# Hybrid decoder trunk on eight cores: weight splits moved to GpSimd, score products of a head pair joined, other fillers at layer boundaries, another order of the first transfers

## What was changed

GpSimd makes both parts of groups 13 to 16, some of it between the masks of the last pair of stick-breaking heads, and group 12's rest comes one pair earlier. The z products of a pair are issued alternately on the two halves of the rows, in one block. Fillers are bf16 with 512 columns, 8 + 8 + 4 with two waits between. The first x tile comes in two halves behind its index weights, the index weights in four transfers, and VectorE scales the first. The masked logits of the softmax are formed with the opposite sign, so that the minimum is the bias and the negation falls away.

```diff
-POOL_HIS = (G_F0, G_F0 + 1)
+POOL_HIS = (G_F0, G_F0 + 1, G_F0 + 2, G_F0 + 3)
-WARM = 14
+FILL = (8, 8, 4)
+IDX_LOADS = {0: 1, 1: 2, 2: 4, 4: 8}
...
                 for k in range(KD):
-                    sp.dma_start(self.xT[:, k, :], io["xT"][k]).then_inc(self.x_landed[k], 16)
-                    sp.dma_start(self.w_idx[:, k, :], io["w_idx"][:, k, :]).then_inc(self.idx_landed[k], 16)
+                    if k in IDX_LOADS:
+                        part = slice(k, IDX_LOADS[k])
+                        sp.dma_start(self.w_idx[:, part, :], io["w_idx"][:, part, :]).then_inc(self.idx_landed[k], 16)
+                    if k == 0:
+                        sp.dma_start(self.xT[:, 0, 0:HALF], io["xT"][0][:, 0:HALF]).then_inc(q["x_half_landed"], 16)
+                        sp.dma_start(self.xT[:, 0, HALF:S], io["xT"][0][:, HALF:S]).then_inc(self.x_landed[0], 16)
+                    else:
+                        sp.dma_start(self.xT[:, k, :], io["xT"][k]).then_inc(self.x_landed[k], 16)
...
                 for h in range(0, HEADS, 2):
                     soft_mask(h)
+                    if h == HEADS - 2:
+                        self.split_hi(pool, G_F0, True)
+                        self.split_hi(pool, G_F0 + 1, True)
                     soft_mask(h + 1)
                     a_mask(h)
+                    if h == HEADS - 2:
+                        self.pool_los(pool, G_F0, G_F0 + 1)
                     a_mask(h + 1)
-                    self.pool_los(pool, G_WO + h // 2, G_WO + h // 2 + 1)
+                    if h < HEADS - 2:
+                        self.pool_los(pool, G_WO + h // 2, G_WO + h // 2 + 1)
+                    if h == HEADS - 4:
+                        self.pool_los(pool, G_WO + 3, G_WO + 4)
...
-                self.pool_los(pool, G_WO + 4, G_WO + 6)
+                self.pool_los(pool, G_F0 + 1, G_F0 + 4)
...
-                def z(h):
-                    m, e = h // 2, h % 2
+                def z(m):
                     pe.wait_ge(q["kb_copied"], 2 * m + 2)
...
-                        pe.wait_ge(q["sub_done"], h - 1)
-                    rows = slice(HD * e, HD * (e + 1))
                     for c in range(2):
-                        ins = pe.matmul(self.ps[:, 2 + 2 * e + c, :], self.qb[rows, m, :],
-                                        self.kb[rows, m, c * HALF:(c + 1) * HALF], start=True, stop=True)
-                    ins.then_inc(q["z_ready"], 1)
+                        for e in range(2):
+                            rows = slice(HD * e, HD * (e + 1))
+                            ins = pe.matmul(self.ps[:, 2 + 2 * e + c, :], self.qb[rows, m, :],
+                                            self.kb[rows, m, c * HALF:(c + 1) * HALF], start=True, stop=True)
+                            if c:
+                                ins.then_inc(q["z_ready"], 1)
...
-                    z(2 * m)
+                    z(m)
                     if m:
                         turn(2 * m - 2, 1)
-                    z(2 * m + 1)
-                    if m:
                         turn(2 * m - 1, 0)
                         pv(2 * m - 2)
...
-                    for _ in range(WARM):
-                        pe.matmul(self.ps[:, 1, 0:P], self.ones[:, :], self.ident[:, :], start=True, stop=True)
+                    moving = self.vis[:, 0:HALF // 2].bitcast(BF16)
+                    for _ in range(n):
+                        pe.matmul(self.ps[:, 1, :], self.ident_bf[:, :], moving, start=True, stop=True)
+
+                def keep_warm(b):
+                    filler(FILL[0])
+                    pe.wait_ge(q["y_squared"], 2 * b + 2)
+                    filler(FILL[1])
+                    pe.wait_ge(q["hg_done"], QUARTERS * b + 1)
+                    filler(FILL[2])
...
-                    link(dve, dve.tensor_tensor_reduce(self.probs[h % 4][:, :], self.banks(2 * (h % 2)), self.mask[:, :], 1.0,
-                                                       NEG_SCORE, ALU.add, ALU.max, self.cell(0, h)))
-                    dve.tensor_scalar(self.cell(1, h), self.cell(0, h), -1.0, None, ALU.mult).then_inc(q["masked"], 1)
+                    dve.tensor_tensor_reduce(self.probs[h % 4][:, :], self.banks(2 * (h % 2)), self.mask[:, :], 1.0,
+                                             -NEG_SCORE, ALU.add, ALU.min, self.cell(0, h)).then_inc(q["masked"], 1)
```

More of the change, by code:

```diff
@@ L240, in __init__ @@
         self.dve_chain, self.act_chain = Chain(s("dve_chain")), Chain(s("act_chain"))
-        names = ("gT_landed vis_landed own_landed gain_landed const vis_ready score_ready idx_scaled xa_hi xa_lo squared "
+        names = ("x_half_landed idx_first_scaled gT_landed vis_landed own_landed gain_landed const vis_ready score_ready idx_scaled xa_hi xa_lo squared "
                  "idx_ready col_ready col_rstd ka_scaled row_ready row_copied kika_done wi_copied swapped kaki_done q_idx dots_ready "
@@ L325, in pool_los @@
         for g in range(a, b):
-            if g in POOL_HIS:
+            if g in POOL_HIS[2:]:
                 self.split_hi(pool, g, True)
@@ L454, in _ @@
                 pool.wait_ge(q["gT_landed"], 16)
-                for k in range(KD):
-                    pool.wait_ge(self.idx_landed[k], 16)
+                for k in range(1, KD):
+                    if k in IDX_LOADS:
+                        pool.wait_ge(self.idx_landed[k], 16)
                     pool.tensor_scalar(self.w_idx[:, k, :], self.w_idx[:, k, :], self.gT[:, k:k + 1], None,
@@ L550, in _ @@
                                    ).then_inc(q["h_gain_ready"], 1)
-                self.pool_los(pool, G_WO + 6, G_F0 + 14)
+                self.pool_los(pool, G_F0 + 4, G_F0 + 14)
                 y_rstd(0)
@@ L578, in _ @@
                 for k in range(KD):
-                    pe.wait_ge(self.x_landed[k], 16)
-                    pe.wait_ge(q["idx_scaled"], k + 1)
+                    if k == 0:
+                        pe.wait_ge(q["x_half_landed"], 16)
+                        pe.wait_ge(q["idx_first_scaled"], 1)
+                    else:
+                        pe.wait_ge(self.x_landed[k], 16)
+                        pe.wait_ge(q["idx_scaled"], k)
                     for c in range(2):
+                        if k == 0 and c == 1:
+                            pe.wait_ge(self.x_landed[0], 16)
                         pe.matmul(self.ps[:, c, :], self.w_idx[:, k, 0:P], self.xT[:, k, c * HALF:(c + 1) * HALF],
@@ L733, in kb_half @@
                     ins.then_inc(used if m % 2 and c else q["kb_ready"], 1)
-                def z(h):
-                    m, e = h // 2, h % 2
+                def z(m):
                     pe.wait_ge(q["kb_copied"], 2 * m + 2)
-                    if h == 0:
+                    if m:
+                        pe.wait_ge(q["sub_done"], 2 * m)
+                    else:
                         pe.wait_ge(q["va_copied"], NT)
-                        pe.wait_ge(q["q_copied"], 1)
-                    elif h == 1:
+                        pe.wait_ge(q["v_copied"], NT)
                         pe.wait_ge(q["q_copied"], 2)
-                        pe.wait_ge(q["v_copied"], NT)
-                    else:
-                        pe.wait_ge(q["sub_done"], h - 1)
-                    rows = slice(HD * e, HD * (e + 1))
                     for c in range(2):
-                        ins = pe.matmul(self.ps[:, 2 + 2 * e + c, :], self.qb[rows, m, :],
-                                        self.kb[rows, m, c * HALF:(c + 1) * HALF], start=True, stop=True)
-                    ins.then_inc(q["z_ready"], 1)
+                        for e in range(2):
[4 more added lines that the diff above has]
+                                ins.then_inc(q["z_ready"], 1)
                 def turn(n, c):
@@ L935, in ff_chunk, with filler @@
                     return chunk
-                def keep_warm():
-                    for _ in range(WARM):
-                        pe.matmul(self.ps[:, 1, 0:P], self.ones[:, :], self.ident[:, :], start=True, stop=True)
+                def filler(n):
+                    moving = self.vis[:, 0:HALF // 2].bitcast(BF16)
[7 more added lines that the diff above has]
+                    filler(FILL[2])
                 turn_feat(0, 2)
@@ L945, in _ @@
                          lambda i: turn_feat(0, 3) if i == 2 else None)
-                keep_warm()
+                keep_warm(0)
                 out_rows(1, G_D0, NFB, ff_chunk(0), ffn(0, G_F0, 1))
-                keep_warm()
+                keep_warm(1)
                 def turn_uv(j):
@@ L980, in _ @@
                 out_rows(2, G_GO, 8, uv_chunk, lambda i: turn_uv(i + 1) if i in (1, 2) else None)
-                keep_warm()
+                keep_warm(2)
                 out_rows(3, G_D1, NFB, ff_chunk(1), ffn(1, G_F1, 3))
@@ L991, in _ @@
                 act.wait_ge(q["gT_landed"], 16)
+                act.wait_ge(q["x_half_landed"], 16)
                 for k in range(KD):
@@ L1108, in raise_p @@
                     buf = self.probs[h % 4][:, :]
```

(18 more changed lines are left out.)

## The program it belongs to

```python
# attention layer: a = rms_norm(h, g0); proj = a @ w_in, split into qa ka va | qi ki wi | qb kb vb
score = sum_h wi[h] * relu(qi[h] @ ki.T)            # indexer, causal; the top 256 keys are kept
ya = softmax(where(kept, qa @ ka.T / 8, -inf)) @ va  # 8 heads, one shared key and value head
z = qb @ kb.T / 8                                    # 8 heads, stick breaking
log_fail = where(key < query, log_sigmoid(-z), 0)
after = reverse_cumsum(log_fail) - log_fail
yb = where(key < query, exp(log_sigmoid(z) + after), 0) @ vb
h = h + rms_norm(concat(ya, yb) @ w_out, g1)
h = h + rms_norm((silu(gate) * up) @ w_ffn_out, g3)  # gate, up = rms_norm(h, g2) @ w_ffn_in
# gated unit: z = gelu(a @ w_in); u, v = split(z); (u * (tril(w_s) @ layer_norm(v) + b_s)) @ w_out
```

## Baseline

| | |
|---|---|
| time, median of 3 | 518.26 us (517.12 to 519.12) |
| profiled execution | 516.95 us, span of its slowest core 515.2 us |
| busy, share of the span | PE 90%, DVE 84%, ACT 65%, POOL 22% |
| PE busy in 20 us from 100, 120, 140, 160, 180 us | 19.15, 17.12, 18.23, 16.14, 16.62 us |
| DVE busy in the same stretches | 14.85, 15.93, 17.40, 17.23, 19.31 us |
| granted clock at 120 to 140 us | 0.74 |
| GB/s at 160 to 180, 180 to 200, 200 to 220, 280 to 300 us | 53, 67, 250, 342 |

### Its profile

How to read it: one execution, slowest core, us unless ns; L and a number is a source line. 1 busy time by engine, 2 the same in 40 slices (tenths; PEclk the granted TensorE clock), 3 DMA queues, 4 the chain that set the end, 5 groups by cost and what they waited for, 6 DMA issues and landing times.

```text
span 515.2 us, 7369 instructions; the slowest of 8 cores (512.2 to 515.2 us)
## 1 busy us (share of the span) xinstructions
PE 465.1 (90%) x2904; PEld 242.3 (47%) x2904; DVE 434.8 (84%) x500; ACT 335.4 (65%) x357; POOL 115.4 (22%) x88
## 2 busy tenths in 40 slices
PE   1999999997999679989999999699978989999995
PEld 0555555843444356654444433444543444444442
DVE  1957999968788899697869997889997987999993
ACT  4954652464453669868467765779758677878961
POOL 3820794752130359022000000210000101000000
PEclk9999999999699989999999999899998989999999
DMA  7967853020211204998999999989989999999951
GB/s 217 336 204 247 284 199 130 3 92 1 83 36 46 83 5 173 294 292 301 246 328 343 343 342 346 351 263 323 325 283 329 341 345 351 334 336 331 343 204 41
DMA packets 19633, 122.00 MB, mean 237 GB/s; under 512 B 2448, under 2 KB 3600, under 8 KB 6160
## 3 DMA queue, kind: packets, MB, share of 16 engines
q1 hardware_dynamic: 19456, 121.54, 71.1%
q10 hardware_dynamic: 144, 0.00, 0.0%
HBM read 120.88 MB, written 0.52 MB: 236 GB/s over the span
## 4 chain that ended last, share of the span: by engine, by line
PE 49%; DVE 28%; ACT 10%; DMA 8%; issue 4%; POOL 1%; DVEq 0%; POOLq 0%; SPq 0%; ACTq 0%
DVE w_lo L300 14%; PE ps L333 7%; PE ps L335 7%; PE ps L334 7%; DMA w_stage<-weights 6%; ACT w_hi L294 5%; PE ps L582 3%; DVE cum L1364 3%; PE ps L748 2%; PE ps L340 2%; PE ps L342 2%; PE ps L341 2%; PE ps L648 2%; PE ps L646 2%; PE ps L644 2%
## 5 line engine op out<-in xcount | busy, mean ns | idle before, releaser
L300 DVE TENSOR_TENSOR w_lo<-w_stage,w_hi 128x2048 bf16<-128x2048 f32 (+1 forms) x91 | 203.5, 2269 | 22.2 <-ACT w_hi L294 21.8
L294 ACT ACTIVATE w_hi<-w_stage 128x2048 bf16<-128x2048 f32 (+1 forms) x101 | 188.1, 1890 | 22.0 <-DMA w_stage<-weights 21.9
L333 PE MATMUL ps<-w_hi,featT 128*128 128x512 bf16 x256 | 98.8, 386 | 4.5 <-issue 1.6
L335 PE MATMUL ps<-w_hi,featT 128*128 128x512 bf16 x256 | 98.9, 386 | 0.0
L334 PE MATMUL ps<-w_lo,featT 128*128 128x512 bf16 x256 | 98.7, 386 | 0.0
L534 POOL TENSOR_SCALAR small<-small 128x1 f32<-128x1 f32 x4 | 5.5, 1364 | 223.9 <-ACT junk L1162 223.9
L300 POOL TENSOR_TENSOR w_lo<-w_stage,w_hi 128x2048 bf16<-128x2048 f32 x12 | 49.1, 4093 | 18.2 <-ACT w_hi L294 18.0
L333 PEld LDWEIGHTS ps<-w_hi,featT 128*128 128x128 bf16 x256 | 25.4, 99 | 34.4 <-issue 3.7
L1304 DVE TENSOR_SCALAR_CACHE_REDUCE junk<-score,small 128x1024 bf16<-128x1024 f32 x31 | 39.6, 1278 | 1.0
L335 PEld LDWEIGHTS ps<-w_hi,featT 128*128 128x128 bf16 x256 | 25.4, 99 | 31.3 <-issue 1.9
L334 PEld LDWEIGHTS ps<-w_lo,featT 128*128 128x128 bf16 x256 | 25.4, 99 | 27.1 <-issue 1.3
(11 more groups left out here) (206 smaller groups left out, 877.0 us busy)
## 6 DMA issues: line engine op xcount, KB each, us to landing
w_stage<-weights SPq DMA_DIRECT2D x102, 1024.0 KB, 10.5
xT<-xT SPq DMA_DIRECT2D x8, 512.0 KB, 10.1
gain<-gains SPq DMA_DIRECT2D x7, 512.0 KB, 10.3
w_idx<-w_idx SPq DMA_DIRECT2D x8, 194.0 KB, 9.5
sw<-spatial_w SPq DMA_DIRECT2D x1, 1024.0 KB, 10.6
v_gain<-v_rows SPq DMA_DIRECT2D x1, 1024.0 KB, 13.1
v_bias<-v_rows SPq DMA_DIRECT2D x1, 1024.0 KB, 14.7
vis<-hidden SPq DMA_DIRECT2D x1, 512.0 KB, 19.3
```

What stands on the lines that cost most here:

```text
L294: eng.activation(hi, src, ACT.Copy).then_inc(self.hi_done, 1)
L300: eng.tensor_tensor(self.w_lo[SLOT_OF[g]][:, a:b], self.stage[STAGE_OF[g]][:, a:b], self.w_hi[SLOT_OF[g]][:, a:b], ALU.subtract).then_inc( ...
L333: pe.matmul(out, x_hi, hi, start=first, stop=False)
L335: return pe.matmul(out, x_lo, hi, start=False, stop=last)
```

## Timing with the edit

Run time stayed within half a per cent, up by 0.36%.

The changed kernel takes 519.10 us, median of 20 runs (516.98 to 522.30), where the kernel before takes 517.33 us in 20 runs of its own (515.93 to 519.12). The ratio is 1.0036 with a 95% interval of 1.0025 to 1.0047: slower by about 1.9 us. The profiled execution has a span of 516.6 us on its slowest core (515.2 us before).

The account below looks back on a forecast made before the run. It took TensorE's initial wait, the chained stick-breaking products and output rows with later weight waits as bounds; 2.5 + 3.5 + 0.5 + 0.8 + 1.5 + 1.5 = 10.3 us gave 508 us, range 503 to 514.

Parts of the forecast that it names:

- The sign: Whole kernel: chance 0.88 of faster by over 0.5%, 0.07 within, 0.05 slower, the strongest slower case being 521 us.
- the start: First index products: half a tile first and VectorE scaling let them begin some 3 us earlier; 2.5 us counted.
- the joined products: Stick-breaking heads: second pair's products take some 2 to 3 us instead of 7, gaining 3.5 us; other pairs 0.5 us.
- GpSimd's gap: Before the last soft mask: two hi parts, 3.8 us, fit into GpSimd's 4.89 us free.
- earlier weights: Behind the softmax heads: output rows bound that stage, so earlier groups and transfers only shrink later weight waits; 1.5 us.
- Fillers: Three boundaries: the new fillers may hold TensorE's clock, 0.5 us each, 1.5 us together.
- Negations: Softmax heads: dropping eight negations of 0.15 us gives 0.8 us.

## Looking back

### Why the prediction was wrong

The prediction was 508 us in a range of 503 to 514; measured were 519.1 us, 0.36% slower than before and not 2% faster. The sign was wrong because of the first step below; of the 12.2 us between the forecast gain of 10.3 and the measured loss of 1.9 it accounts for 5.8 (1.5 us of gain counted, 4.3 us lost), the start for 2.5, the joined products for 2.1. The rest is taken up at the end.

**The step that failed: GpSimd's gap.** The prediction held that two hi parts of 1.90 us fit into the 4.89 us that GpSimd has free before the last soft mask, and that earlier splits and transfers then give 1.5 us. It read that gap from GpSimd's side alone. VectorE works through it with instructions that read two operands from SBUF, and in these traces GpSimd's splits and casts and such instructions did not run beside each other. This is the main cause of the measured outcome. A mask step that takes 1.23 us alone took 5.13 us because GpSimd's 4.07 us split of group 12 had started 0.01 us before it, and ended 1.07 us behind that split. With GpSimd's part put back alone, the kernel took 515.8 us, 0.47% less than the kernel before on the same chip; with only that part added to the kernel before it took 524.0 us, 1.16% more. With the one split of group 12 moved behind the mask step, that step took 1.23 us again and the kernel 517.4 us, 0.05% less than before. Another split, of group 13, took its turn behind the last mask instead, so the stretch had one split less. So of the some 4.3 us that the part costs in the changed kernel, 2.1 hang on having that split beside the mask step. The rest goes with the casts in the last pair (a scan beside them took 2.97 us and not 2.28; VectorE had waited 0.77 us ahead of it for heads that TensorE and ScalarE turned late) and the next split, which took 6.10 us beside a scan and held the last mask by 1.43 us. TensorE, left idle meanwhile, then worked at a granted clock of 0.50 for 5 us; how much of that is GpSimd's doing stays open, since without its part the clock from 175 to 180 us is below 1.00 on all cores too (0.50 to 0.84).

The trace of the kernel before could have shown it. There the first of the two mask steps ran into GpSimd's split of group 11: it took 2.23 us where 1.22 us is its length with GpSimd quiet, and ended 1.09 us behind the split.

The Trainium skill, page "SBUF — State Buffer", section "Who interferes with whom", states that a VectorE instruction with two SBUF inputs contends with a GpSimd instruction that reads SBUF, that the shared ports are an exclusive lock, and that the order of issue decides who blocks. By that rule the mask step would end one free run, 1.2 us, behind GpSimd's 174.00 us, at 175.2 (an estimate); the trace has 175.07, so it agrees. From the other side the trace has a split of 6.10 us instead of 4.07, started 0.06 us behind a scan that reads one buffer as both operands.

**What the moved splits gave back: 1.75 us, and 0.9 of it was lost.** The prediction held that the output rows bound the stage behind the softmax heads, so that taking two splits from VectorE gains nothing there and earlier weights give 1.5 us later. The transfers did come earlier: over eight cores the mean rate from 180 to 220 us rose from 170 to 203 GB/s. But it fell from 310 to 156 GB/s at 220 to 240 us, as the loads waited for stages in use (on the slowest core, between 195 and 235 us, 9.7 us for splits of VectorE and 8.9 us for splits of GpSimd); what can be moved early is limited by the stages. And it was VectorE that ended the stage before the change: its four splits, 8.90 us without a gap, kept it from the first product with the gain for 1.63 us after TensorE had finished. With two of them on GpSimd, the way from the end of the softmax heads to that product shortened from 14.8 to 13.0 us. Now, however, TensorE's 20 fillers begin behind the start of that product instead of 1.63 us before it, and stand in front of the turn: from the product to the copy of the turned features it took 5.05 us, against 4.13 us with the same fillers and without GpSimd's part. No run separates the earlier loads from the relief of VectorE.

**The start, counted with 2.5 us, gave nothing.** The first product does start 3.8 us earlier, but the index projection ends where it did, and the new order alone measured a ratio of 0.9994. The prediction looked at transfers and TensorE and left out GpSimd, which scales the tiles. Beside a VectorE that adds and splits from SBUF it needs 2.4 us per tile instead of 1.29, which is TensorE's own pace, so a lead that is lost does not come back. And it was lost in part to the transfers, for which the prediction had taken off 0.5 us: the weights of the last four tiles came in one piece at about 17.5 us, and GpSimd waited for them on five of eight cores, TensorE then for GpSimd. No run took VectorE's instructions away at the start or split that transfer, so how much belongs to each is not shown.

**Joined products: mechanism right, term too large.** Counted with 4.0 us, measured with 1.9 us (with the products apart again the changed kernel was 0.72% slower than the kernel before, and not 0.36%). The block came out at 3.78 us for 7.07 us of products, not 2 to 3 us: it ran at the low clock (0.50), where the 1.06 us, read off two such products of the indexer, is a full-clock figure. That two products on the two halves of the rows cost no more than one was right: at a clock nearly as low (0.58) the two of one head alone took 3.76 us. Behind the joined block the clock at 150 to 160 us was 0.66 to 0.83 on six of the eight cores and 1.00 on all before; what that gives back was not measured.

**Fillers: right at two of three boundaries.** Counted with 1.5 us, measured with 2.0 us: with the old ones the changed kernel was 0.75% slower than the kernel before, and not 0.36%. The granted clock over 20 us rose to 1.00 on all eight cores around the second boundary (mean before 0.88) and around the third (0.94), but only from 0.92 to 0.94 around the first. There they stand in front of the turn, 0.7 us longer than the old ones, and only because of GpSimd's part, as said above.

**Negations, 0.8 us.** Eight of 0.15 us would be 1.2; the prediction counted 0.8 without saying why. Not run by themselves. From the last soft mask to the end of the softmax heads the kernel without the GpSimd part took 27.3 us, the kernel before 28.4 us, which would fit 0.8 to 1.2 us; in the changed kernel the late last mask eats it (28.4 us).

**What stays open.** Undone one at a time, the parts give -1.9 (joining), -2.0 (fillers), 0 (start) and +4.3 us (GpSimd), with the negations near -1: together about -0.6 us, where +1.9 us was measured. Each undoing has an interval of 1 to 1.5 us either side, so the gap may be no more than that, or the gains overlap; the runs don't tell. That the change without its GpSimd part gained 2.4 us, and not the 4.7 us of the other parts together, leaves the same question, and with it the last 1.8 us of the 12.2.

### What to carry to other kernels

A gap in GpSimd's timeline is free only if VectorE, in the same stretch, has no instruction with two SBUF operands that is on the chain; look at both timelines together before work is moved there. To check it afterwards, compare each VectorE instruction's duration with the same instruction elsewhere: one that is longer and ends about one free run behind a GpSimd instruction was blocked (here 1.07 and 1.09 us behind it, with a free run of 1.22 us). The kernel before the change may show it already. Where work is taken from the engine that ends a stage, look at what then ends it: here the fillers no longer fitted into the wait. And an earlier start of a pipeline is worth nothing before the slowest engine in it, its helpers included, has been found for every later tile.

### What the runs showed of the hardware

- A VectorE instruction with two operands in SBUF and a split or cast of GpSimd excluded each other in both directions: 1.23 us became 5.13 us on VectorE, and 4.07 us became 6.10 us on GpSimd. A VectorE instruction with one of its two operands in PSUM kept its 1.22 us beside such a split.
- GpSimd's scaling of 128x388 float32 by a column took 1.29 us with VectorE idle beside it and 2.4 us on average beside VectorE's two-operand instructions.
- Four float32 products on 64 rows each, alternating between the two halves of the rows, took 3.78 us at a granted clock of 0.50, where in the kernel with the heads apart the two products of each head took 3.76 and 3.78 us at 0.58 and 0.50; two such products took 1.06 us at a granted clock of 1.00.
- At the second and third boundary 20 bf16 fillers of 512 columns, cut in three by waits, went with a granted clock of 1.00 over 20 us where 14 float32 fillers of 128 columns left 0.88 and 0.94; over all three boundaries they were worth 2.0 us.
